# A diffusion backbone layer on eight cores: norm-transpose and QKV projection reordered across token tiles

**Profile.** How to read it: one execution, slowest core, us unless ns; L and a number is a source line. 1 busy time by engine, 2 the same in 40 slices (tenths; PEclk the granted TensorE clock), 3 DMA queues, 4 the chain that set the end, 5 groups by cost and what they waited for, 6 DMA issues and landing times.

```text
span 3435.6 us, 43097 instructions; the slowest of 8 cores (3419.5 to 3435.6 us)
## 1 busy us (share of the span) xinstructions
PE 2220.3 (65%) x17160; PEld 1389.7 (40%) x17160; DVE 1768.4 (51%) x3058; ACT 1179.4 (34%) x2408; POOL 1000.0 (29%) x903
## 2 busy tenths in 40 slices
PE   1222336778146777777777777776557646399999
PEld 1111112333035566556665666665223223144444
DVE  0223333215647666666666667666344344366666
ACT  0321114534454444444444443333332332411121
POOL 1003221000266555555655555555000000000000
PEclk8556665569558766666767676666778778599999
DMA  9330000010000000000000000001845244022222
GB/s 152 89 68 0 0 0 1 1 25 13 0 1 1 1 1 1 1 1 1 1 1 1 1 1 1 1 1 25 172 61 86 37 61 74 0 37 37 37 37 98
DMA packets 74983, 97.34 MB, mean 28 GB/s; under 512 B 8608, under 2 KB 62880, under 8 KB 74784
## 3 DMA queue, kind: packets, MB, share of 16 engines
q0 software_dynamic: 61584, 66.10, 13.0%
q1 hardware_dynamic: 13200, 28.49, 2.6%
HBM read 152.29 MB, written 8.39 MB: 47 GB/s over the span
## 4 chain that ended last, share of the span: by engine, by line
PE 48%; POOL 20%; DVE 16%; ACT 10%; DMA 4%; issue 3%; POOLq 0%; DVEq 0%; ACTq 0%; SPq 0%
PE pb L354 42%; POOL arena L370 20%; DVE arena L370 9%; ACT arena L366 8%; PE pb L357 4%; DMA arena<-w_ada 3%; DVE arena L376 2%; DVE arena L374 2%; PE pb L352 2%; ACT arena L383 1%; DVE arena L379 1%; DMA arena<-w_in 1%; DVE arena L385 1%; DVE arena L592 0%; DVE arena L388 0%
## 5 line engine op out<-in xcount | busy, mean ns | idle before, releaser
L354 PE MATMUL pb<-arena 128*128 128x128 bf16 (+10 forms) x14628 | 1958.6, 290 | 502.0 <-POOL arena L370 169.6
L354 PEld LDWEIGHTS pb<-arena 128*128 128x128 bf16 (+3 forms) x14628 | 1179.6, 113 | 1205.3 <-POOL arena L370 244.5
L370 POOL TENSOR_TENSOR arena<-arena 128x512 bf16<-128x512 bf16 (+6 forms) x826 | 940.9, 1168 | 981.6 <-DVE arena L370 677.7
L370 DVE TENSOR_TENSOR arena<-pb,arena 128x512 bf16<-128x512 f32 (+5 forms) x1129 | 652.2, 629 | 768.0 <-PE pb L354 412.5
L383 ACT ACTIVATE arena<-pb 128x512 bf16<-128x512 f32 (+6 forms) x962 | 557.8, 648 | 934.2 <-PE pb L354 581.0
L357 PE MATMUL pb<-arena 128*128 128x128 bf16 (+1 forms) x1908 | 225.7, 295 | 682.4 <-POOL arena L370 251.7
L370 DVE TENSOR_TENSOR arena<-arena,pb 128x512 f32<-128x512 f32 (+4 forms) x568 | 380.0, 682 | 210.1 <-PE pb L354 196.5
L357 PEld LDWEIGHTS pb<-arena 128*128 128x128 bf16 (+1 forms) x1908 | 173.5, 139 | 739.3 <-POOL arena L370 269.7
L366 ACT ACTIVATE arena<-pb 128x512 f32<-128x512 f32 (+4 forms) x452 | 235.2, 533 | 570.2 <-PE pb L354 552.8
L370 DVE TENSOR_TENSOR arena<-arena 128x512 bf16<-128x512 bf16 (+9 forms) x445 | 358.2, 833 | 123.5 <-ACT arena L366 61.0
L366 ACT ACTIVATE arena<-arena 128x8 f32<-128x8 f32 (+9 forms) x445 | 223.2, 507 | 471.6 <-DVE arena L391 225.9
(11 more groups left out here) (20 smaller groups left out, 123.5 us busy)
## 6 DMA issues: line engine op xcount, KB each, us to landing
arena<-w_in POOLq DMA_DIRECT2D x24, 1024.0 KB, 12.2
arena<-x SPq DMA_DIRECT2D x32, 512.0 KB, 4.5
arena<-w_mlp POOLq DMA_DIRECT2D x16, 1024.0 KB, 8.5
arena<-w_ada POOLq DMA_DIRECT2D x12, 1024.0 KB, 12.4
arena<-w_out POOLq DMA_DIRECT2D x8, 1024.0 KB, 10.6
out<-arena SPq DMA_DIRECT2D x16, 512.0 KB, 2.7
arena<-bada SPq DMA_DIRECT2D x2, 512.0 KB, 15.1
arena<-ctx SPq DMA_DIRECT2D x2, 512.0 KB, 18.2
```

Source lines behind the costliest of these rows:

```text
L354: S.op("pe", lambda e: e.matmul(out, lhsT, rhs, start=start, stop=stop), r=r, w=w)
L370: S.op(eng, lambda e: e.tensor_tensor(out, in0, in1, op), r=r, w=w)
```

**Starting point.**

| what | value |
|---|---|
| time, median of 2 runs | 3440.79 us (3440.33 to 3441.25) |
| profiled execution, its own time | 3437.45 us |
| span of the slowest core in the profile | 3435.6 us (cores 3419.5 to 3435.6) |
| busy share of the span | PE 65%, DVE 51%, ACT 34%, POOL 29% |
| chain that ended last, by engine | PE 48%, POOL 20%, DVE 16%, ACT 10%, DMA 4%, issue 3% |
| one stretch of the projection stage, 300 to 360 us | busy PE 18.14, DVE 19.94, ACT 10.58, POOL 19.75 of 60 us; granted PE clock 0.61 |
| one stretch of the MLP's norm stage, 2920 to 2960 us | busy PE 6.20, DVE 11.79, ACT 20.56, POOL 0.00 of 40 us; granted PE clock 0.50 |

**Task.**

```python
def rms_norm(x, g):
    xf = x.astype(jnp.float32)
    return xf * lax.rsqrt(jnp.mean(xf * xf, axis=-1, keepdims=True) + EPS) * g.astype(jnp.float32)
...
    h = rms_norm(x, g_norm1) * (1.0 + sc1) + sh1
    hc = rms_norm(ctx, g_norm1) * (1.0 + csc1) + csh1
    aq, ak, av, dq, dk, dv, dz, da, db, ga, gd = split_cols(h @ w_in)
...
    q_a = axial_rope(rms_norm(heads(aq, ATTN_Q_HEADS), q_norm_g), row, col)
    k_a = axial_rope(rms_norm(heads(ak, ATTN_KV_HEADS), k_norm_g), row, col)
    v_a = heads(av, ATTN_KV_HEADS)
    k_ac = rms_norm(heads(cak, ATTN_KV_HEADS), k_norm_g)
    y_attn = window_ctx_attention(q_a, k_a, v_a, k_ac, v_ac, attn_sink)
    o_dl, _, _ = bidir_delta(*dn_inputs(dq, dk, dv, da, db), s_cf, s_cb)
...
    x_new = x.astype(jnp.float32) + gt1 * merge(y_attn, o_dl, dz, ga, gd)
    x_new = x_new + gt2 * mlp(x_new, sh2, sc2)   # mlp begins with rms_norm(s, g_norm2) * (1 + scale) + shift
```

**Modification.** norm_transpose is split into nt_front (sum of squares, root, scaling) and nt_back (transposes, evictions). norm_transpose_seq issues the front of tile k+1 before the back of tile k; the load of x, where there is one, is issued just ahead of its front. The projection loop is split into p2_proj (matmuls), p2_mid (value copy, gates, norm and rotary of keys and queries) and p2_back (transposes of keys and queries and their copies), issued as proj(t+2), mid(t+1), back(t). No operation, tile or shape is changed.

```diff
--- before.py
+++ after.py
@@ -494,7 +494,7 @@
     stat = A.alloc("stat", [128, 64], F32)
     r_stat = Res("stat")
 
-    def norm_transpose(src_ap, r_src, dstT, tokslice, r_dst, Acoef, Bcoef, r_ab, bufs, i):
+    def nt_front(src_ap, r_src, bufs, i):
         junk, r_junk, xn, r_xn = bufs
         ss = stat[:, (i % 8) * 4:(i % 8) * 4 + 1]
         tm = stat[:, (i % 8) * 4 + 1:(i % 8) * 4 + 2]
@@ -503,6 +503,9 @@
         act(junk, src_ap, AF.Square, accum=ss, r=[r_src, r_stat], w=[r_junk, r_stat])
         rstd_from_ss(rs, ss, 1.0 / D, tm, r_stat, r_stat, r_stat)
         ts("dve", xn, src_ap, rs, ALU.mult, r=[r_src, r_stat], w=[r_xn])
+
+    def nt_back(dstT, tokslice, r_dst, Acoef, Bcoef, r_ab, bufs, i):
+        junk, r_junk, xn, r_xn = bufs
         _, pbb, r_pb = nb()
         for c in range(8):
             tr(pbb[:, c * 128:(c + 1) * 128], xn[:, c * 128:(c + 1) * 128], cB("ident"),
@@ -516,24 +519,39 @@
                 ts("dve", dst, pbb[:, c * 128:(c + 1) * 128], Acoef[:, c:c + 1], ALU.mult, Bcoef(c), ALU.add,
                    r=[r_pb] + r_ab, w=[r_dst])
 
+    def norm_transpose_seq(items):
+        for k, it in enumerate(items):
+            if k == 0:
+                if it.get("pre"):
+                    it["pre"]()
+                nt_front(it["src"], it["r_src"], it["bufs"], it["i"])
+            if k + 1 < len(items):
+                nx = items[k + 1]
+                if nx.get("pre"):
+                    nx["pre"]()
+                nt_front(nx["src"], nx["r_src"], nx["bufs"], nx["i"])
+            nt_back(it["dstT"], it["tok"], it["r_dst"], it["A"], it["B"], [r_coef, r_modv], it["bufs"], it["i"])
+
     xbuf = [A.alloc("xbuf%d" % i, [128, D], F32) for i in range(2)]
     r_xbuf = [Res("xbuf%d" % i) for i in range(2)]
     junk = A.alloc("junk", [128, D], BF16)
     r_junk = Res("junk")
     xnb = [A.alloc("xn%d" % i, [128, D], BF16) for i in range(2)]
     r_xnb = [Res("xn%d" % i) for i in range(2)]
+    items = []
     for t in range(NT):
         src = ctx_d[t * 128:(t + 1) * 128, :] if t < 2 else x_d[(t - 2) * 128:(t - 1) * 128, :]
         xb, r_xb = xbuf[t % 2], r_xbuf[t % 2]
-        S.dma("sp", [(xb, src)], w=[r_xb])
         if t < 2:
             Ac = coef[:, 1, :]
             Bc = (lambda c: modv[:, c, 1:2])
         else:
             Ac = coef[:, 0, :]
             Bc = (lambda c: modv[:, c, 0:1])
-        norm_transpose(xb, r_xb, hT, slice(t * 128, (t + 1) * 128), r_hT[t], Ac, Bc, [r_coef, r_modv],
-                       (junk, r_junk, xnb[t % 2], r_xnb[t % 2]), t)
+        items.append(dict(src=xb, r_src=r_xb, dstT=hT, tok=slice(t * 128, (t + 1) * 128), r_dst=r_hT[t], A=Ac, B=Bc,
+                          bufs=(junk, r_junk, xnb[t % 2], r_xnb[t % 2]), i=t,
+                          pre=(lambda xb=xb, src=src, r_xb=r_xb: S.dma("sp", [(xb, src)], w=[r_xb]))))
+    norm_transpose_seq(items)
     if "hT" in debug:
         r_all = Res("hTall")
         S.wait_only("pool", [r.w for r in r_hT])
@@ -610,9 +628,10 @@
         tt("pool", xr.rearrange("p (h d) -> p h d", h=nh), xt_, xu, ALU.add, r=[r_xt, r_xu], w=[r_xr])
         return xr, r_xr
 
-    for t in range(NT):
+    tstate = {}
+
+    def p2_proj(t):
         lat = t - 2 if t >= 2 else None
-        wk = wk2[t % 2]
         psq, _, r_psq = nb()
         pskv, _, r_pskv = nb()
         if lat is not None:
@@ -622,6 +641,13 @@
         for k in range(8):
             mm(pskv[:, 0:288], hT[:, k, t * 128:(t + 1) * 128], wkv[:, k, :], start=(k == 0), stop=(k == 7),
                r=[r_hT[t], r_wkv], w=[r_pskv])
+        tstate[t] = {"psq": (psq, r_psq), "pskv": (pskv, r_pskv)}
+
+    def p2_mid(t):
+        lat = t - 2 if t >= 2 else None
+        wk = wk2[t % 2]
+        psq, r_psq = tstate[t]["psq"]
+        pskv, r_pskv = tstate[t]["pskv"]
         cp("act", vA[:, t, :, 0:64], pskv[:, 128:256].rearrange("p (h d) -> p h d", h=2), r=[r_pskv], w=[r_vA[t]])
         gt_, r_gt = wk["gt"]
         xa = gt_[:, 24:40]
@@ -634,19 +660,35 @@
         act(xb_, pskv[:, 272:288], AF.Exp, scale=-1.0, r=[r_pskv], w=[r_gt])
         ts("dve", xb_, xb_, 1.0, ALU.add, r=[r_gt], w=[r_gt])
         recip(ball[:, t, :], xb_, r=[r_gt], w=[r_g[t]])
-        kr, r_kr = qk_norm_rope(pskv[:, 0:128], r_pskv, 2, kg_b, lat, "k", wk)
+        tstate[t]["kr"] = qk_norm_rope(pskv[:, 0:128], r_pskv, 2, kg_b, lat, "k", wk)
+        if lat is not None:
+            tstate[t]["qr"] = qk_norm_rope(psq[:, 0:512], r_psq, 8, qg_b, lat, "q", wk)
+
+    def p2_back(t):
+        lat = t - 2 if t >= 2 else None
+        kr, r_kr = tstate[t]["kr"]
         _, pbb, r_pb = nb()
         for g in range(2):
             tr(pbb[0:64, g * 128:(g + 1) * 128], kr[:, g * 64:(g + 1) * 64], cB("ident"), r=[r_kr, r_cb], w=[r_pb])
         cp("dve", kT[0:64, :, t * 128:(t + 1) * 128], pbb[0:64, 0:256].rearrange("p (g t) -> p g t", g=2),
            r=[r_pb], w=[r_kT[t]])
         if lat is not None:
-            qr, r_qr = qk_norm_rope(psq[:, 0:512], r_psq, 8, qg_b, lat, "q", wk)
+            qr, r_qr = tstate[t]["qr"]
             _, pbb2, r_pb2 = nb()
             for h in range(8):
                 tr(pbb2[0:64, h * 128:(h + 1) * 128], qr[:, h * 64:(h + 1) * 64], cB("ident"), r=[r_qr, r_cb], w=[r_pb2])
             cp("act", qT[0:64, :, lat * 128:(lat + 1) * 128], pbb2[0:64, :].rearrange("p (h t) -> p h t", h=8),
                r=[r_pb2], w=[r_qT[lat]])
+
+    p2_proj(0)
+    p2_proj(1)
+    p2_mid(0)
+    for t in range(NT):
+        if t + 2 < NT:
+            p2_proj(t + 2)
+        if t + 1 < NT:
+            p2_mid(t + 1)
+        p2_back(t)
     gp = [A.alloc("gp%d" % i, [128, NT, 16], BF16) for i in range(3)]
     r_gp = Res("gp")
     gr = [A.alloc("gr%d" % i, [128, NT, 16], F32) for i in range(2)]
@@ -1188,11 +1230,13 @@
 
     nblk = int(os.environ.get("P6_BLOCKS", 4))
     for b in range(nblk):
+        items = []
         for i in range(4):
             lt = 4 * b + i
-            S.dma("sp", [(xall[:, lt, :], x_d[lt * 128:(lt + 1) * 128, :])], w=[r_xall[lt]])
-            norm_transpose(xall[:, lt, :], r_xall[lt], hTb, slice(i * 128, (i + 1) * 128), r_hTb[i], coef[:, 0, :],
-                           (lambda c: modv[:, c, 0:1]), [r_coef, r_modv], (junk6, r_junk6, xn6[i % 2], r_xn6[i % 2]), lt)
+            items.append(dict(src=xall[:, lt, :], r_src=r_xall[lt], dstT=hTb, tok=slice(i * 128, (i + 1) * 128), r_dst=r_hTb[i],
+                              A=coef[:, 0, :], B=(lambda c: modv[:, c, 0:1]), bufs=(junk6, r_junk6, xn6[i % 2], r_xn6[i % 2]), i=lt,
+                              pre=(lambda lt=lt: S.dma("sp", [(xall[:, lt, :], x_d[lt * 128:(lt + 1) * 128, :])], w=[r_xall[lt]]))))
+        norm_transpose_seq(items)
         wz, r_wz = wslab(win_v[:, :, 2304:2816], 8)
         for i in range(4):
             lt = 4 * b + i
@@ -1274,9 +1318,12 @@
     r_h2T = [Res("h2T%d" % i) for i in range(16)]
     m1b = [[A.alloc("m1b%d_%d" % (i, tb), [128, 4, 512], BF16) for tb in range(4)] for i in range(2)]
     r_m1b = [[Res("m1b%d_%d" % (i, tb)) for tb in range(4)] for i in range(2)]
+    items = []
     for lt in range(16):
-        norm_transpose(xall[:, lt, :], r_xall[lt], h2Th[lt // 8], slice((lt % 8) * 128, (lt % 8 + 1) * 128), r_h2T[lt], coef[:, 2, :],
-                       (lambda c: modv[:, 24 + c, 0:1]), [r_coef, r_modv], (junk6, r_junk6, xn6[lt % 2], r_xn6[lt % 2]), lt)
+        items.append(dict(src=xall[:, lt, :], r_src=r_xall[lt], dstT=h2Th[lt // 8], tok=slice((lt % 8) * 128, (lt % 8 + 1) * 128),
+                          r_dst=r_h2T[lt], A=coef[:, 2, :], B=(lambda c: modv[:, 24 + c, 0:1]),
+                          bufs=(junk6, r_junk6, xn6[lt % 2], r_xn6[lt % 2]), i=lt))
+    norm_transpose_seq(items)
     e1, r_e1 = es6[0]
     e2, r_e2 = es6[1]
     out_toks = []
```

**After the run.** Run time went down by 5.9%.

| what | before | after |
|---|---|---|
| time | 3441.2 us | 3238 us (ratio of the times) |
| ratio, 95% interval | | 0.9411 [0.9361, 0.9461] |
| span of core 7 in the profile | 3430.3 us | 3220.6 us |

The kernel became 5.9% faster, about 203 us; the forecast was 3245 us. 3238 us is 3441.2 x 0.9411.

What follows compares the result with a forecast made beforehand. No engine is near full; chains of short dependent steps across in-order engines bound the changed stages. Norm stages 81 us plus projection stage 115 us make 196 us off 3440.8: about 3245 us, range 3210 to 3285.

Steps and rivals of the forecast that it cites:

- Norm stages, forecast 81 us: Norm stages of 18, 4 times 4 and 16 tiles: 25 pairs at 3.25 us less each, 81 us.
- some hand-overs: Norm stages: hand-overs between engines that leave the chain, estimated at about 0.4 us per pair of tiles.
- Period of the projection stage, forecast about 10.2 us: Projection stage: about 10.2 us a tile remain, VectorE, ScalarE and GpSimd alternating inside one tile, not overlapped between tiles.
- the wait for the key transposes: Projection stage: VectorE holds the query reduction until keys are transposed and copied; 1.38 us leave the chain.
- 0.35 back for the key copy: Projection stage: the key copy returns to the chain, estimated at about 0.35 us, leaving 7.37 of 7.72 us gained.
- what would come back, at 20 us: Projection stage: if the GpSimd addition gives no overlap, 20 us of the forecast gain come back.
- Sum of the projection stage, forecast 115 us: Projection stage: 7.37 us over 16 latent tiles, 118 us, less some 3 for filling, gives 115 us.
- the filling at the start: Projection stage: a loss of some 3 us for filling, taken off the 118 us gain.
- Its one tile, of 17.54 us: Projection stage before the change: stretch between two query transposes, 343.03 to 360.57, from which the per-tile gain was counted.
- The slower way: Latent tiles: overlapping VectorE and GpSimd stretch each other, longer queues delay transposes; over 6 us more each, about 3460 us; slower 0.01.
- The clock: Rival in the norm-half run: halves share a gain, such as higher granted TensorE clock; under 55 us, ratio above 0.984.

Runs made afterwards that it cites:

- the norm half alone: Projection loop put back as before the change, new front/back order kept in all three norm stages: ratio 0.9749, 3361 to 3363 us.
- the projection half alone: New projection loop kept, each norm tile taken through front and back at once as before: ratio 0.9602, 3311 to 3313 us.

**Why the prediction was right, and where a term was off.**

**The main cause.** The time fell by 203 us (ratio 0.9411) because, in stages that are chains of short steps across in-order engines, TensorE's share of a tile, and in the projection stage part of GpSimd's last addition, now runs beside the next tile's steps. The time counts the slowest core of a run; on core 7, 128.6 of the 209.7 us of difference come from the projection stage (301.5 to 172.9 us) and about 81 from the norm stages; attention, convolution, delta rule and MLP took the same time within 0.2 us. The halves were also run apart: the norm half alone gave a ratio of 0.9749 (3361 us), the projection half alone 0.9602 (3311 us).

**Norm stages, forecast 81 us: right.** The prediction took 3.25 us from each pair of tiles, two sets of transposes of 1.05 us, one scaling of 0.75 and some hand-overs. A pair went from 12.41 to 9.14 us, 3.27 us less. After the change the chain of a pair holds no transposes and one scaling, as the prediction had it. By stage the forecast was about 29 us for the first, 26 for the four merge blocks and 26 for the MLP's; measured were 30.1, 24.4 and 26.8. In the merge blocks two errors cancel in part. Three of them gained 7.0 us each instead of 6.5, but the first gained 3.5, and only 2.5 of that in its norms: after the change its first matmuls wait for weights (a wait of 24.78 us, which ends 3.0 us after the norms' last eviction), and the rest of the earlier end of the norms is lost there.

**Period of the projection stage, forecast about 10.2 us: right in size, by two errors that cancel.** The prediction moved four things off the chain (query transposes 1.06, projections 3.97, GpSimd's last addition 1.31, the wait for the key transposes 1.38 us) and put 0.35 back for the key copy. The measured period is 10.15 us. That the sum came out so close is luck.

- Overstated: the addition leaves the chain only by half. An early VectorE step of the next tile, on 128x16 numbers, stands until GpSimd is done and takes 0.88 us instead of 0.17. With the addition cut to one head the step took 0.18 and the period 9.44 us, so this costs 0.7 us a tile, about 11 us in all. The prediction had named this as what would come back, at 20 us. The Trainium skill, "SBUF — State Buffer", section "Who interferes with whom", says that VectorE and GpSimd share one pair of SBUF ports as an exclusive lock, that tensor_scalar can take it in its two-port modes, and that whoever comes second blocks. By that rule the step could not end before the addition, and the trace agrees (268.22 against 268.19 us). Which mode the step ran in, no run here shows.
- Understated: the value copy on ScalarE, 0.28 us, and its hand-over also leave the chain, since the projections are ready early, and the key copy costs less than was put back. From the end of the step before to the next tile's first exponential lie now 0.31 us (266.78 to 267.09), before 0.54 (346.11 to 346.65). The prediction had this stretch growing by 0.35 instead, so about 0.6 us a tile are explained, nearly the 0.7 lost.

**Sum of the projection stage, forecast 115 us, measured 128.6.** The mis-sized term is the filling at the start. The prediction charged 3 us for it; it was a gain of 11.5 us. From the stage's first matmul to the first latent tile's sum over query heads it took 24.04 us before (237.71 to 261.75) and 12.57 after (208.07 to 220.64), because the two context tiles and the first latent tile's projections overlap as well, which the prediction left out: before, the projections of the second context tile (2.05 us) and of the first latent tile (5.43 us) stood in the way one after the other. The rest fits: between the first and the last latent tile there are 15 periods, each shorter by 7.81 us (17.98 to 10.17 on average), 117 us, where the prediction had 16 times 7.37, 118 us. Its one tile, of 17.54 us, lay below the mean because its projections (3.97 us) were among the faster ones; others in the stage took up to 5.4.

**What carries the gain in the projection stage.** Early projections, with the key transposes behind the query steps, give only a part, 4.9 of 7.8 us a tile. With the projections one tile ahead and each tile's transposes and copies at once behind its norm and rotary steps, a tile took 13.10 us and the kernel 3283 us (ratio 0.952). With the transposes and copies moved behind the next tile's norm and rotary steps, TensorE's order unchanged, it took 10.15 us and 3239 us (ratio 0.9389), no slower than with projections two tiles ahead. By the chains of waits it is the ScalarE queue that this frees: the copy of the queries has to wait for GpSimd's addition and the transposes, and no longer holds the next tile's first ScalarE step while it waits. The copy of the keys on VectorE moved in the same run; its share was not measured apart.

**The slower way came on one step only.** VectorE and GpSimd stretching each other was to add over 6 us a tile. It added the 0.7 us of the step above; steps of its form took 17.2 us in the whole stage instead of 6.3, no other kind of VectorE step took over 1.1 us more there, and GpSimd's busy time grew by 0.2 us (87.6 to 87.8).

**The clock is no rival.** In the projection stage the granted TensorE clock, a mean over its two levels (0.5 and 1 of full speed, 1.2 and 2.4 GHz), rose from 0.63 to 0.68, but no matmul is left in that stage's chain, and the MLP, which TensorE fills at a granted clock of 1.00, took the same time (447.2 and 447.0 us).

**What to carry to other kernels.**

Where the chain of waits walks through all engines once for each tile and none is near full, look for the copy at the end of a tile that waits in an in-order queue ahead of the next tile's first step; putting it behind the next tile's norm and rotary steps was worth 2.95 us a tile here, while a second tile of lead for the matmuls left the period as it was. Charge a GpSimd operation as overlapped only after looking at which VectorE steps fall beside it: a tiny one stood still for it here. Norms that end earlier helped here only as far as the weights behind them had landed.

**What was not expected of the hardware.**

- A VectorE tensor_scalar on 128x16 float32 numbers took 0.88 us beside a GpSimd addition of 128x512 and 0.17 to 0.18 us without it. VectorE's addition just ahead, of a PSUM and an SBUF operand to 128x16 numbers, ran in 0.15 us in both cases, although GpSimd's addition began 0.02 us after it did.
